# Expert rows addressed by choice and token, and the last block's rows added by one-hot products

## The edit

The DRAM tensor `expert_rows` has 1280 rows in place of 4608: the row for choice k and token n is k * 640 + n. The stores of the blocks go to those addresses, so that the rows of a token tile lie in order, and SyncE reads each of the five tiles with one plain DMA (both choices, 1 MB) in place of the ten indirect gathers. Those reads wait for the store of the last block but one only. The last block is not stored. Its rows stay in `yb`, and for each token tile a 128 x 128 matrix that holds the gate where a token's row lies in the last block, and zero elsewhere, is built on VectorE, turned on TensorE, and multiplied with `yb`; VectorE adds the two halves of the product from PSUM. The rows of that block in DRAM are the zeros written earlier. In the final part, the work is shared in another way: ScalarE weighs the second choice of tiles 3 and 4 and scales the normalised tiles, GpSimd adds those two weighed tiles and multiplies tiles 0 to 3 by the gain, ScalarE's root takes the mean and EPS in one instruction, with its table loaded ahead, and VectorE keeps the other additions, the inverses and the last tile.

```diff
@@ -1816,6 +1816,9 @@
                 hN = ring[:, 0:2, :].rearrange("p a b -> p (a b)")[:, 0:T * D].rearrange("p (t d) -> p t d", t=T)
                 yg = ring[:, 2:5, :].rearrange("p a b -> p (a b)")[:, 0:2 * T * D].rearrange("p (i d) -> p i d", i=2 * T)
                 gf = ring[:, 4, 2 * D:3 * D]
+                late = [ring[:, 5, o:o + T * P].rearrange("p (t n) -> p t n", t=T) for o in (0, T * P)]
+                late_T = ring[:, 1, D:D + T * P].rearrange("p (t n) -> p t n", t=T)
+                late_banks = ((2, 3), (4, 7), (0, 1), (5, 6), (2, 3))
...
@@ -1873,8 +1882,16 @@
                         sp.dma_start(hN[:, :, :], hrows.rearrange("(t p) d -> p t d", p=P)).then_inc(h_in, 16)
                         sp.wait_ge(w2_done, end)
                         sp.dma_start(gf, a["g_final"].partition_broadcast(P)).then_inc(gf_in, 16)
+                        last = last_block(sp)
+                        sp.wait_ge(out_stored, last * 16)
+                        pairs = ys.rearrange("(k t p) d -> t p k d", k=2, t=T)
                         for t in range(T):
-                            sp.wait_ge(y_ready, t + 1)
+                            sp.dma_start(yg[:, 2 * t:2 * t + 2, :], pairs[t]).then_inc(fetched[t], 16)
+                        for t in range(T):
+                            if t < T - 1:
+                                sp.wait_ge(y_ready, t + 1)
+                            else:
+                                sp.wait_ge(last_ready, 1)
                             dst = a["y_prompt"][0, t * P:(t + 1) * P, :] if t < TP else a["y_sample"].rearrange("b q d -> (b q) d")
                             store(sp, dst, hN[:, t, :])
...
@@ -1888,9 +1905,10 @@
                         nc.gpsimd.memset(idx[:, NBLK:], 2 * NTOK).then_inc(cleared, 1)
                         nc.gpsimd.tensor_copy(ids[:, :, 0], route[:, R_P:R_P + 1].broadcast_to([P, T])).then_inc(cleared, 1)
                         nc.gpsimd.tensor_copy(ids[:, :, 1], route[:, R_TILE:R_TILE + T]).then_inc(cleared, 1)
-                        pool.wait_ge(cleared, 7)
+                        nc.gpsimd.memset(tiny[:, :], EPS).then_inc(cleared, 1)
+                        pool.wait_ge(cleared, 8)
                         bound = pool.to_reg(NTOK - 1)
-                        last_row = pool.to_reg(NSLOT - 1)
+                        last_row = pool.to_reg(2 * NTOK - 1)
...
@@ -1908,18 +1926,23 @@
                         pool.wait_ge(first_ready, 1)
                         gather(idx0[:, 0:1])
 
+
+                        def put_rows():
+                            pool.indirect_dma_start(out=ys, out_offset=bass.IndirectOffsetOnAxis(ap=ix[:, 1:2], axis=0),
+                                                    in_=yb[:, :], in_offset=None, bounds_check=last_row,
+                                                    oob_is_err=False).then_inc(out_stored, 16)
+
                         def store_rows(q):
 
                             pool.wait_ge(out_ready, q + 1)
                             nc.gpsimd.tensor_copy(ix[:, 1:2], to[:, bass.ds(q - 1, 1)]).then_inc(copied_to, 1)
                             pool.wait_ge(copied_to, q)
                             pool.sem_inc(waited, 1)
-                            pool.indirect_dma_start(out=ys, out_offset=bass.IndirectOffsetOnAxis(ap=ix[:, 1:2], axis=0),
-                                                    in_=yb[:, :], in_offset=None, bounds_check=last_row,
-                                                    oob_is_err=False).then_inc(out_stored, 16)
+                            put_rows()
 
                         pool.wait_ge(planned, 1)
                         n = count_of_blocks(pool)
+                        last = last_block(pool)
                         pool.wait_ge(idx_ready, 1)
                         pool.wait_ge(turned, 1)
                         gather_block(1, idx[:, 1:2])
...
@@ -1928,18 +1951,19 @@
                             pool.wait_ge(turned, q + 1)
                             gather_block(q + 1, idx[:, bass.ds(q + 1, 1)])
                             store_rows(q)
-                        store_rows(n)
                         pool.wait_ge(gathered, n * 16 + 16)
                         pool.sem_inc(waited, 1)
-                        pool.wait_ge(out_stored, n * 16)
+                        pool.wait_ge(out_stored, last * 16)
                         pool.sem_inc(waited, 1)
-                        for t in range(T):
-                            for k in range(2):
-                                i = 2 * t + k
-                                pool.indirect_dma_start(
-                                    out=yg[:, i, :], out_offset=None, in_=ys,
-                                    in_offset=bass.IndirectOffsetOnAxis(ap=slots[:, k * T + t:k * T + t + 1], axis=0),
-                                    bounds_check=last_row, oob_is_err=False).then_inc(fetched[i], 16)
+
+                        pool.wait_ge(h_in, 16)
+                        for t in range(3, T):
+                            pool.wait_ge(weighted, t - 2)
+                            nc.gpsimd.tensor_tensor(hN[:, t, :], hN[:, t, :], yg[:, 2 * t + 1, :], ALU.add).then_inc(second_in, 1)
+                        pool.wait_ge(gf_in, 16)
+                        for t in range(T - 1):
+                            pool.wait_ge(scaled, t + 1)
+                            nc.gpsimd.tensor_tensor(hN[:, t, :], hN[:, t, :], gf, ALU.mult).then_inc(y_ready, 1)
 
                     @block.tensor
...
@@ -2040,6 +2064,22 @@
                             pair(m * 2, 0, m)
                             pair(m * 2 + 1, 1, m)
 
+                        pe.wait_ge(late_in, 1)
+                        for t in range(T):
+                            ins = nc.tensor.transpose(ps[t // 4][:, (t % 4) * P:(t % 4 + 1) * P], late[0][:, t, :], ident[:, :])
+                        ins.then_inc(late_turned, 1)
+                        n = count_of_blocks(pe)
+                        pe.wait_ge(late_ready, 1)
+                        pe.wait_ge(half_out, 1)
+                        pe.wait_ge(out_ready, n + 1)
+                        for t in range(T):
+                            if t == T - 1:
+                                pe.wait_ge(combined, 1)
+                            for half in range(2):
+                                ins = nc.tensor.matmul(ps[late_banks[t][half]][:, :], late_T[:, t, :],
+                                                       yb[:, half * 512:(half + 1) * 512], start=True, stop=True)
+                            ins.then_inc(late_done, 1)
+
                     @block.scalar
                     def _(act):
...
@@ -2059,17 +2099,34 @@
                         silu(0)
                         hidden(0)
                         n = count_of_blocks(act)
+                        last = last_block(act)
                         with act.Fori(1, n) as q:
                             silu(q)
                             hidden(q)
+
+                        act.wait_ge(w2_done, n)
+                        act.wait_ge(out_stored, last * 16)
+                        nc.scalar.copy(yb[:, 0:512], ps[5][:, :]).then_inc(half_out, 1)
+                        act.wait_ge(late_turned, 1)
+                        nc.scalar.copy(late_T[:, 0:4, :], ps[0][:, :].rearrange("p (t n) -> p t n", t=4))
+                        nc.scalar.copy(late_T[:, 4, :], ps[1][:, 0:P]).then_inc(late_ready, 1)
+                        for t in range(3, T):
+                            act.wait_ge(fetched[t], 16)
+                            nc.scalar.mul(yg[:, 2 * t + 1, :], yg[:, 2 * t + 1, :], gate[:, 1, t:t + 1]).then_inc(weighted, 1)
+                        act.wait_ge(cleared, 8)
+                        nc.scalar.activation(tiny[:, 1:2], tiny[:, 0:1], ACT.Sqrt).then_inc(table_in, 1)
 
                         for t in range(T):
                             act.wait_ge(combined, t + 1)
                             if t:
                                 act.wait_ge(squared, t)
                             nc.scalar.activation(sq[:, :], hN[:, t, :], ACT.Square, accum_out=ss[:, t:t + 1]).then_inc(squared, 1)
-                            act.wait_ge(mean, t + 1)
-                            nc.scalar.activation(ss[:, t:t + 1], ss[:, t:t + 1], ACT.Sqrt).then_inc(root, 1)
+                            act.wait_ge(squared, t + 1)
+                            nc.scalar.activation(ss[:, t:t + 1], ss[:, t:t + 1], ACT.Sqrt, bias=tiny[:, 0:1],
+                                                 scale=1.0 / D).then_inc(root, 1)
+                            if t < T - 1:
+                                act.wait_ge(inverse, t + 1)
+                                nc.scalar.mul(hN[:, t, :], hN[:, t, :], ss[:, t:t + 1]).then_inc(scaled, 1)
 
...
@@ -2226,18 +2283,18 @@
 
                         rows(0)
 
-                        v.tensor_copy(slots[:, :], rk[:, 0])
                         dve.wait_ge(lists_in, 1)
```

(99 more changed lines are left out.)

## The computation

```python
h = h + HierMoE(RMSNorm(h))          # h: 640 x 1024, float32
# HierMoE: eid (640 x 2), gate (640 x 2) from the router; rows sorted by expert, in blocks
ys = lax.map(expert_block, (xs, block_e))            # (silu(xb @ w1) * (xb @ w3)) @ w2
out = zeros.at[row_tok].add(ys * row_w[:, None])     # two expert rows for each token
y = RMSNorm(h + out) * g_final                       # h*rsqrt(mean(h*h)+EPS)*g
```

## Baseline

| | us |
|---|---|
| time, median of 3 runs | 1265.35 |
| lowest and highest of them | 1264.95, 1265.42 |
| the profiled execution's own time | 1261.62 |
| span of the profile | 1259.8 |
| PE busy | 1090.9 (87%) |
| DVE busy | 450.7 (36%) |
| ACT busy | 313.6 (25%) |
| POOL busy | 95.9 (8%) |
| mean DMA rate over the span | 262 GB/s |

### One profiled run, no edit

How to read it: one execution, slowest core, us unless ns; L and a number is a source line. 1 busy time by engine, 2 the same in 40 slices (tenths; PEclk the granted TensorE clock), 3 DMA queues, 4 the chain that set the end, 5 groups by cost and what they waited for, 6 DMA issues and landing times. The chain is left out here.

```text
span 1259.8 us, 16558 instructions
## 1 busy us (share of the span) xinstructions
PE 1090.9 (87%) x6313; PEld 713.1 (57%) x6314; DVE 450.7 (36%) x1045; ACT 313.6 (25%) x720; POOL 95.9 (8%) x147
## 2 busy tenths in 40 slices
PE   5999889999888979999789949999899987899860
PEld 4978556887566767898657843444334432344320
DVE  5432654533956455603454362111111111111106
ACT  7130644301667443403345110000000000000002
POOL 2110001100010000000000000111001010001103
PEclk9999999999998999999999969999899989999995
DMA  9113522133507946615079289999999999999956
GB/s 289 62 45 126 193 78 71 57 110 138 189 6 258 420 174 227 246 68 201 1 268 373 99 351 395 426 427 426 431 424 428 426 429 428 425 429 427 426 230 250
DMA packets 75323, 329.98 MB, mean 262 GB/s; under 512 B 18257, under 2 KB 19042, under 8 KB 62978
## 3 DMA queue, kind: packets, MB, share of 16 engines
q1 hardware_dynamic: 64690, 302.95, 59.9%
q0 software_dynamic: 7696, 18.40, 3.9%
q10 hardware_dynamic: 2880, 7.87, 1.6%
HBM read 294.52 MB, written 43.54 MB: 268 GB/s over the span
## 5 line engine op out<-in xcount | busy, mean ns | idle before, releaser
L1997 PE MATMUL bank<-ring,xT 128*64 128x512 f32 x1152 | 261.9, 611 | 26.0 <-DMA ring<-in_w 24.1
L1997 PEld LDWEIGHTS bank<-ring,xT 128*64 128x64 f32 x1152 | 97.1, 141 | 187.4 <-issue 174.6
L2014 PE MATMUL bank<-ring,hT 128*64 128x512 f32 x576 | 130.8, 607 | 18.9 <-ACT hT L2056 11.5
L2245 DVE TENSOR_TENSOR sg<-bank,sg 128x512 f32<-128x512 f32 x18 | 12.5, 692 | 263.3 <-PE bank L1997 263.3
L2014 PEld LDWEIGHTS bank<-ring,hT 128*64 128x64 f32 x576 | 48.3, 139 | 89.0 <-issue 89.0
L234 DVE TENSOR_TENSOR ring_r<-ring,ring_r 128x512 fp32r<-128x512 f32 x128 | 80.4, 686 | 20.1 <-ACT ring_r L229 19.8
L275 PE MATMUL bank<-ring_r,nH_r 128*128 128x512 f32 x200 | 79.9, 400 | 0.6 <-PE bank L277 0.3
L276 PE MATMUL bank<-ring_r,nH_r 128*128 128x512 f32 x200 | 78.3, 391 | 0.0
L277 PE MATMUL bank<-ring_r,nT_r 128*128 128x512 f32 x200 | 78.3, 391 | 0.0
L229 ACT CAST ring_r<-ring 128x512 fp32r<-128x512 f32 x128 | 70.3, 618 | 29.0 <-PEq L1683 18.7
L2052 ACT ACTIVATE sg<-bank 128x512 f32<-128x512 f32 x18 | 10.7, 597 | 262.9 <-PE bank L1997 262.9
(11 more groups left out here) (423 smaller groups left out, 1784.1 us busy)
## 6 DMA issues: line engine op xcount, KB each, us to landing
ring<-in_w SPq DMA_DIRECT2D x96, 2048.0 KB, 36.1
expert_rows<-rozero SPq DMA_DIRECT2D x1, 18432.0 KB, 55.3
ring<-in_w_in SPq DMA_DIRECT2D x6, 2048.0 KB, 11.4
ring<-in_cache_mem_k SPq DMA_DIRECT2D x8, 1024.0 KB, 7.2
ring<-in_cache_mem_v SPq DMA_DIRECT2D x8, 1024.0 KB, 10.0
ring<-in_cache_fox_k SPq DMA_DIRECT2D x8, 512.0 KB, 6.5
ring<-in_cache_fox_v SPq DMA_DIRECT2D x8, 512.0 KB, 7.5
ring<-in_cache_diff_k SPq DMA_DIRECT2D x8, 512.0 KB, 6.0
```

What stands on the lines that cost most here:

```text
L1997: ins = nc.tensor.matmul(ps[2 + i][64 * x:64 * x + 64, :], xT[:, k, 64 * x:64 * x + 64], w(2 * i + x, t)[:, k, :], start=k == 0, stop=k == ...
L2014: ins = nc.tensor.matmul(ps[5 + half][64 * x:64 * x + 64, :], hT[:, k, 64 * x:64 * x + 64], w(4 + x, t)[:, k, half * 512:(half + 1) * 512] ...
L2245: nc.vector.tensor_tensor(hh[:, :], ps[3][:, :], sg[:, :], ALU.mult).then_inc(hid_done, 1)
```

## Timing with the edit

Change in run time: -0.25%.

The changed kernel takes 1262.01 us (median of 22 runs, 1257.91 to 1266.07) against 1265.43 us of the kernel before, run in turn with it (22 runs, 1260.04 to 1269.46). The ratio is 0.9975, with a 95% interval of 0.9965 to 0.9986: about 3.4 us faster, where 8.3 us were forecast. Single executions of one kernel differ by up to 9.4 us, so the traces are compared over stretches of their own ends and not by their spans.

A forecast was written before the change was run, and what follows sets the result against it. Weight transfers bound the kernel up to the last block; after it, reads, then ScalarE's pace end at 1248.5, plus a 3.05 us store: 1251.5, 8.3 us less than the 1259.8 span. Predicted 1257.0 us, range 1252.0 to 1261.5.

The forecast's parts named there:

- The weights' stage stays as it is: Up to the last block: weight transfers bound the kernel at 420 GB/s, and the change leaves them alone.
- the smaller zero fill brings nothing: Zero fill of the expert rows: making it smaller saves nothing, as TensorE is busy through most of it.
- The reads wait for the last store but one: Reads of expert rows: that store lands at 1204.6, then they stand behind the residual rows, landed at 1220.
- The first tile lands near 1222.5: After the residual rows: each 1 MB tile takes 2.5 us at 420 GB/s, the last landing near 1232.5.
- TensorE's first product at the low clock in about 3 us: After VectorE's copy ends at 1228.4: product about 3 us, addition 1.4 us to 1233, first square near 1234.
- ScalarE sets the pace with 2.85 us per tile: From the first square: 2.85 us for each of four tiles, 3 us for the last, ending at 1248.5.
- GpSimd's work as a risk: Final part: GpSimd's additions and multiplications, with no measured row of that size, may cost some us.
- The reads might share the DMA engines with the last w2 weights: Last block: 5 MB of reads delay the last products by up to 12.5 us, ending near 1269.5; given little chance.

## Looking back

### Why the forecast had the direction right and the size wrong

The change made the kernel 3.4 us faster (1262.01 against 1265.43 us) where 8.3 us were forecast, and 1262.01 lies 0.5 us above the top of the range given. All times below that name no kernel median are read from the traces; "the final part" is the stretch from the first weighing of an expert row to the issue of the last output transfer.

**The main cause of the outcome.** The early reads do what they were meant to do: counted from the start of the last w1/w3 products, the first weighing comes after 19.9 us in place of 28.35, 8.4 us sooner. But the final part behind it grows from 24.3 to 28.9 us and takes 4.6 of them back; with 0.2 us more at the last landing, 3.7 are left to the end of the span. The forecast had let it grow by 1.7 us only.

The gain can be had without reading early. The kernel before, with only the new addresses and plain reads after the last store, has a final part of 21.8 us and ran at 0.9978 (0.9963 to 0.9993) of the kernel before, where the whole change runs at 0.9975 (0.9965 to 0.9986). These times cannot tell the two apart. From the start of the last w1/w3 products to the end the traces have 53.4 us with plain reads alone and 52.0 with the whole change. Of these 1.4 us nothing would be left if TensorE's clock had been as high there in the first trace as in the second: plain reads alone began their w2 products 11.3 us after that start, at a granted clock of 0.80 in the w1/w3 products, the changed kernel 9.8 us after it, at 1.00. With the low clock in both they would stay, since the reads of the changed kernel land later than the products end in either case (with its w1/w3 products at 8.45 us a variant of it needed 52.05). Seven of the eight traces have the low clock there. So reading during the last block, and adding that block by products, brought at most some 1.4 us over the plain reads by the traces, and nothing that the times can show.

**Why the final part is 7 us longer than with plain reads alone.** Two chains of nearly equal length lie side by side. On VectorE, the products add ten additions of 0.64 us, 6.4 us, and a copy (0.69 us) and a wait for TensorE (1.43 us) before them. On the other side, the shared work runs in series. ScalarE weighs tile 4 when the last read has landed, 9.9 us after the first weighing, then loads the root's table, and starts its first square 12.45 us after the first weighing; in the run with plain reads alone the first square came 2.6 us after it. From the second tile on each tile passes through square, root, inverse and scaling in 2.75 us. Each chain was taken away by itself:

- With the sharing undone, so that VectorE weighs, adds, inverts and finishes every tile alone, the final part took 28.7 us: 6.9 more than with plain reads alone, which is about what the products cost without the sharing. VectorE then needs 2.6 us for each of the last tiles, no more than the 2.75 us of the shared chain.
- With the sharing kept, and the last block's matrices, products and additions left out, it took 27.8 us: 6.0 more than with plain reads alone, which is about what the sharing costs without the products.

Neither alone gives back more than 1.1 us, since the other chain is nearly as long. Taking both away at once in an early-reading kernel was not tried, and needs another way to add the last block.

**Point by point:**

- *The weights' stage stays as it is, the smaller zero fill brings nothing.* Right: the fill landed after 23.4 us in place of 55.3, and the next stage's first transfer followed the fill's issue by 69.5 us against 69.3.
- *The reads wait for the last store but one and then stand behind the residual rows on their queue, without holding up the w2 weights.* Right: the last w2 weights came 9.8 us after the last w3 weights, their own 4 MB at 427 GB/s. With the loads of the residual rows and the gain cut to 64 KB each, the whole final part moved 7.1 us forward and kept its length.
- *The first tile lands near 1222.5, counted on the trace before, 18.4 us after the start of the last w1/w3 products.* Late by 1.5 us: it came after 19.9. The gain's 0.5 MB, which stand between the residual rows and the reads, were left out of the sum; they take 1.2 us at 427 GB/s.
- *VectorE's copy of its half of the last block, then TensorE's first product at the low clock in about 3 us, then VectorE's addition set the first square, 11.5 us after the first weighing.* The product was slower than forecast (from 1233.23 to the addition at 1237.12, at a granted clock of 0.50), but it isn't what the square waits for: with VectorE's copy moved ahead of all weighings and the products 6.5 us earlier, the time from the first weighing to the first square stayed at 12.44 us. What sets it is ScalarE's own order: tile 4's weighing behind the last read, and the table load behind that. The forecast had most of what this sum needs: it let the last tile land 10.0 us after the first, and the table load takes 1.28 us in the trace before too. With the weighing of 1.15 us between them the square could not start before some 12.5 us. With the second choices of tiles 3 and 4 weighed by VectorE instead, and its copy first, the square came after 9.2 us.
- *From the first square on ScalarE sets the pace with 2.85 us per tile, and all is done in 14.5 us.* The pace is right from the second tile on (2.75), the sum is short: 16.4 us. It left out what GpSimd does to VectorE. One weighing beside a GpSimd addition took 3.23 us in place of 1.28, and two additions and the first inverse stood behind it, so that ScalarE waited 2.06 us for that inverse in place of 0.23; the last operation took 1.90 us in place of 1.29. The forecast named GpSimd's work as a risk and put no time to it. No run took only this effect away. With VectorE's copy moved ahead and the hand-off of tiles 3 and 4 undone, the weighing was back at 1.3 us, ScalarE still waited 2.43 us for the first inverse, as VectorE had more to do before it, and the time from the last w1/w3 products to the end fell from 52.0 to 50.3 us.
- *The reads might share the DMA engines with the last w2 weights and hold up the last products.* This did not happen, as the 9.8 us above show.

The step that failed is the length of the final part: 26.0 us were forecast from the first weighing to the end of the last operation, and 28.9 measured. The first square came 0.9 us later behind the first weighing than forecast, because it waits for ScalarE's weighing of the last tile and the table load and not for TensorE's product; and the rest took 1.9 us longer, since GpSimd's effect on VectorE was put at nothing: by the durations it cost 1.8 us at the first inverse and 0.6 at the last operation, against some 0.4 us that the shorter pace gave back. With the 1.5 us of the later reads and 0.1 to 0.2 us at the last landing these are the 4.6 us between the 47.4 us forecast and the 52.0 measured from the start of the last w1/w3 products to the end. Nor did the forecast ask what the plain reads would bring on their own.

### What to carry to other kernels

Price each part of a change on its own before the sum: here the simplest part, plain reads in place of gathers, was worth the whole within what the times can tell. Work taken from the busiest engine and handed to two others in series only helps if their chain per tile is shorter than what was taken away (here 2.75 us against 2.6), and if it can start as early: an engine that must first serve the last tile to land starts the chain of the first tile behind it. Count the hand-offs as well as the busy time. And a transfer issued early on a busy queue lands when the bytes ahead of it have passed, so list every transfer ahead of it, the small ones too (0.5 MB cost 1.2 us here).

### What the runs showed of the hardware

In these traces a VectorE operation on two operands in SBUF was held up by a GpSimd operation under way, and the reverse. Operations of the changed kernel's final part:

```profile
1235.72 4.76 POOL L1962 TENSOR_TENSOR ring<-ring 128x1024 f32<-128x1024 f32 x2 [38.75 <-ACT ring L2115]
...
1246.96 2.35 POOL L1966 TENSOR_TENSOR ring<-ring 128x1024 f32<-128x1024 f32 x1 [0.32 <-ACT ring L2129]
...
1248.36 1.27 DVE L2346 TENSOR_TENSOR ring<-ring,bank 128x512 f32<-128x512 f32 x2
...
1252.45 2.34 POOL L1966 TENSOR_TENSOR ring<-ring 128x1024 f32<-128x1024 f32 x1 [0.40 <-ACT ring L2129]
```

GpSimd's second addition runs to 1240.48; VectorE's weighing, begun at 1238.33, ends at 1241.56, 1.08 us after that. The last operation, begun at 1253.98, ends at 1255.88, 1.09 us after the end of GpSimd's last multiplication at 1254.79. With VectorE's copy of the last block moved ahead of the weighings it was the same: GpSimd's additions to 1240.71, the weighing begun at 1238.40 to 1241.78, 1.07 us later. The reverse shows in the run with that copy first and tiles 3 and 4 weighed by VectorE alone: a GpSimd multiplication begun at 1241.75 took 3.36 us in place of 2.35, and VectorE's weighings ran to 1242.88. Additions that read one operand from PSUM kept their time beside GpSimd: two of them took 1.27 us from 1248.36 on, the first and part of the second inside GpSimd's operation of 1246.96 to 1249.31. The Trainium skill, page "SBUF — State Buffer", section "SBUF: two separate sides", describes the port pair that the two engines share as "an exclusive lock, not a bandwidth split", which an operation of VectorE with two SBUF inputs also takes against a GpSimd operation that reads SBUF; these durations agree with it.

The products at the two levels of TensorE's clock, in a window of the changed kernel (busy us of PE, PEld, DVE, ACT and POOL, granted clock, DMA share, GB/s):

```profile
1233.00:1237.00 4.00, 3.77 (x5) 1.70 (x6) 2.66 (x3) 1.25 (x2) 1.28 (x1) 0.50 0.19 77
```

and of the run with VectorE's copy of the last block moved ahead of the weighings:

```profile
1226.00:1230.00 4.00, 3.08 (x8) 1.44 (x8) 2.78 (x4) 0.85 (x3) 0.00 (x0) 1.00 0.69 280
```

After 8.54 us of idle time the clock granted is 0.50, 1.2 GHz of 2.4; the first tile's two products then take about 3.8 us. With the copy first, 0.92 us of idle time stand before them, the clock is 1.00, and sixteen records, four tiles, take 7.13 us, 1.8 us per tile. The end came no earlier for it (52.05 us from the start of the last w1/w3 products to the end in place of 52.0), since the products are not what the final part waits for.
